# 21 of 36 modulation blocks as row-summed products on VectorE

**Trace summary.** How to read it: one execution, slowest core, us unless ns; L and a number is a source line. 1 busy time by engine, 2 the same in 40 slices (tenths; PEclk the granted TensorE clock), 3 DMA queues, 4 the chain that set the end, 5 groups by cost and what they waited for, 6 DMA issues and landing times.

```text
span 2784.0 us, 59491 instructions
## 1 busy us (share of the span) xinstructions
PE 2708.9 (97%) x23696; PEld 2595.9 (93%) x23696; DVE 1814.2 (65%) x2505; ACT 1340.9 (48%) x1872; POOL 800.4 (29%) x768
## 2 busy tenths in 40 slices
PE   6999999999999999999999999999999999999999
PEld 4999999999999999999976998999889999987999
DVE  4755746787647557567466765766876666588764
ACT  3434434445445444444445444445764454477543
POOL 1322412124314224134001330321743223046330
PEclk9999999999999999999999999999999999999999
DMA  8766666575666766666621454565325655641554
GB/s 313 259 249 213 242 240 215 200 254 204 243 237 220 247 207 228 240 220 240 244 78 61 159 182 158 184 201 192 130 78 195 202 179 192 202 156 62 179 191 158
DMA packets 151712, 546.44 MB, mean 196 GB/s; under 512 B 16688, under 2 KB 20576, under 8 KB 151136
## 3 DMA queue, kind: packets, MB, share of 16 engines
q1 hardware_dynamic: 147632, 534.84, 55.8%
q10 hardware_dynamic: 3888, 8.86, 0.9%
HBM read 541.80 MB, written 1.84 MB: 195 GB/s over the span
## 4 chain that ended last, share of the span: by engine, by line
PE 89%; DVE 7%; ACT 2%; issue 1%; DMA 1%; ACTq 1%; SPq 0%; DVEq 0%
PE ps L414 28%; PE ps L416 27%; PE ps L415 27%; PE ps L441 2%; DVE w_lo L394 2%; DMA modraw<-wmod 1%; PE ps L825 1%; PE ps L809 1%; PE ps L798 1%; ACT w_hi L386 0%; ACTq L1562 0%; DVE xT L1956 0%; DVE h_lo L1606 0%; DVE xT L1972 0%; PE ps L893 0%
## 5 line engine op out<-in xcount | busy, mean ns | idle before, releaser
L394 DVE TENSOR_TENSOR w_lo<-raw,w_hi 128x1024 fp32r<-128x1024 f32 x874 | 1128.6, 1308 | 601.1 <-ACT w_hi L386 599.5
L414 PE MATMUL ps<-h_hi,w_hi 128*128 128x256 f32 (+1 forms) x4928 | 1383.8, 281 | 25.6 <-DVE h_lo L1606 13.0
L415 PE MATMUL ps<-h_lo,w_hi 128*128 128x256 f32 (+1 forms) x4928 | 1366.6, 277 | 0.0
L416 PE MATMUL ps<-h_hi,w_lo 128*128 128x256 f32 (+1 forms) x4928 | 1366.0, 277 | 0.0
L386 ACT ACTIVATE w_hi<-raw 128x1024 fp32r<-128x1024 f32 x874 | 894.5, 1053 | 482.1 <-PE ps L416 477.9
L414 PEld LDWEIGHTS ps<-h_hi,w_hi 128*128 128x128 f32 x4928 | 927.9, 188 | 47.3 <-issue 27.8
L415 PEld LDWEIGHTS ps<-h_lo,w_hi 128*128 128x128 f32 x4928 | 929.6, 189 | 0.8
L416 PEld LDWEIGHTS ps<-h_hi,w_lo 128*128 128x128 f32 x4928 | 928.9, 189 | 0.0
L2270 POOL CAST u_hi<-ut 128x256 fp32r<-128x256 f32 (+1 forms) x258 | 246.8, 957 | 1296.6 <-DVE ut L1764 738.4
L414 PE MATMUL ps<-u_hi,w_hi 128*128 128x256 f32 (+1 forms) x2064 | 575.4, 279 | 0.5 <-DVE ut L1658 0.2
L415 PE MATMUL ps<-u_lo,w_hi 128*128 128x256 f32 (+1 forms) x2064 | 570.0, 276 | 0.0
(11 more groups left out here) (317 smaller groups left out, 1747.3 us busy)
## 6 DMA issues: line engine op xcount, KB each, us to landing
raw<-wst SPq DMA_DIRECT2D x874, 512.0 KB, 3.7
modraw<-wmod SPq DMA_DIRECT2D x132, 512.0 KB, 5.3
headraw<-wmod SPq DMA_DIRECT2D x12, 512.0 KB, 10.0
mtab<-mixtabs ACTq DMA_DIRECT2D x2, 1673.5 KB, 7.0
xT<-xin ACTq DMA_DIRECT2D x2, 1024.0 KB, 23.2
atab<-attabs ACTq DMA_DIRECT2D x1, 1024.0 KB, 5.9
out<-xT SPq DMA_DIRECT2D x1, 1024.0 KB, 4.8
skew<-sqb ACTq DMA_DIRECT2D x1, 768.0 KB, 3.3
```

Of the source, the lines that this page charges most:

```text
L394: dve.tensor_tensor(w_lo[:, s, :], raw[:, s, :], w_hi[:, s, :], ALU.subtract).then_inc(S("lo_ready"), 1)
L414: pe.matmul(psum, wh, hi, start=start, stop=False)
L415: pe.matmul(psum, wh, lo, start=False, stop=False)
L416: return pe.matmul(psum, wl, hi, start=False, stop=stop)
```

**Timings so far.**

| | before |
|---|---|
| median of 3 runs | 2788.02 us (2786.2 to 2788.61) |
| profiled execution, its own time | 2785.79 us |
| its span in the profile | 2784.0 us |
| granted TensorE clock, mean | 0.996 |
| TensorE busy | 2708.9 us, 97% |
| VectorE busy | 1814.2 us, 65% |
| ScalarE busy | 1340.9 us, 48% |
| GpSimd busy | 800.4 us, 29% |
| chain that ended last | TensorE 89%, VectorE 7%, ScalarE 2% |
| VectorE busy in 760 to 790 us, within a dn stage | 13.41 of 30.00 us |

**Task.**

```python
mx = (silu(c) @ w_mod[i] + b_mod[i]).reshape(B, N_MOD, 1, D).transpose(1, 0, 2, 3)
mz = (silu(c_ctx) @ w_mod[i] + b_mod[i]).reshape(N_MOD, D)
...
def adaln_in(x, g, shift, scale):
    return rmsnorm(x, g) * (1 + scale) + shift
def adaln_out(x, y, g, gate, weight):
    return x + weight * gate * rmsnorm(y, g)
```

**Modification.** Blocks 4 to 7, 11, 12 and 16 to 20 stay on TensorE, at other places for some. The other 21 (8 to 10, 13 to 15, 21 to 35) are loaded with the outputs on the partitions, and VectorE multiplies each 128 x 1024 tile with `silu(c)` and then `silu(c_ctx)`, which lie as the same row on all partitions, and sums along the row (`accum_out`). Blocks 28 to 35 are made for x alone. That is 13 x 8 + 8 x 4 = 136 such operations, two a position in the dn stages 1, 3, 9 and 11, one or two in stage 13, and one at some or all positions of the rest. The two rows are loaded in the head by ScalarE's queue, ahead of the wait for `c`. The tile `biasA` holds one of the rows until stage 15, so its own load moves from stage 1 to there.

```diff
-MOD_AT = [(0, 3), (0, 7), (0, 11), (0, 15), (0, 19), (1, 3), (2, 5), (2, 12), (2, 19), (3, 5), (4, 2), (4, 6),
...
+MOD_AT = {4: (0, 3), 5: (0, 7), 6: (0, 11), 7: (0, 15), 11: (2, 4), 12: (2, 11), 16: (4, 2), 17: (4, 6), 18: (6, 1),
+          19: (6, 5), 20: (8, 5)}
...
+    tail = [(19, 1), (20, 1), (21, 1)]
+    full = [(k, 2) for k in range(10)] + [(10, 1)]
+    for n, places in [(0, tail), (1, full), (2, tail), (3, full), (8, tail), (9, full), (10, tail), (11, full),
+                      (12, tail), (13, [(k, 2) for k in range(2)] + [(k, 1) for k in range(2, 11)]),
+                      (14, [(k, 1) for k in (0, 2, 3, 16, 17, 18, 19, 20, 21)]), (15, [(k, 1) for k in range(11)]),
+                      (16, [(k, 1) for k in range(4)])]:
...
+        def dot(dve, m, q, v):
+
+            n = DOT_NUMBER[m, q, v]
+            if n == 0:
+                dve.wait_ge(S("rows_ready"), 2)
+            if v == 0:
+                dve.wait_ge(S(f"mod_landed{q}"), 64 + 16 * (m - 3))
+            column = 4 * m + q
+            chunk = modraw[:, q, :].rearrange("p (a t) -> p a t", a=4)
+            products = chunk
+            if v < vectors_of(m) - 1:
+                products = sq[:, :, :].rearrange("p a (b t) -> p (a b) t", b=2)
+                if n >= 2:
+                    dve.wait_ge(S("dotted"), n - 1)
+            dve.scalar_tensor_tensor(products, chunk, 1.0, (c_row, biasA)[v][:, :, :], ALU.mult, ALU.mult,
+                                     accum_out=MOD[:, m // 18, column % 72, v:v + 1]).then_inc(S("dotted"), 1)
+            if q == 3 and v == vectors_of(m) - 1:
+                dve.wait_ge(S("dotted"), n + 1)
+                target = MOD[:, :, :, :].rearrange("p l n v -> p (l n) v")[:, 4 * m:4 * m + 4, 0:v + 1]
+                b = VEC["bmod"] + 4 * m
+                dve.tensor_tensor(target, target, vec[:, b:b + 4].unsqueeze(2).broadcast_to([P, 4, v + 1]),
+                                  ALU.add).then_inc(S("mod_added"), 1)
+                dve.wait_ge(S("mod_added"), 2 * m - DOT_BLOCKS.index(m) + 1)
+                coefficients(dve, m, v + 1)
...
             def load_mod(m, q):
-                if m >= 4:
-                    sp.wait_ge(S("mod_summed"), m)
-                sp.dma_start(mod_tile(m, q), wmod[m, q]).then_inc(S(f"mod_landed{m % 4}"), 16)
+                if m >= 4 and m - 1 in PE_BLOCKS:
+                    sp.wait_ge(S("mod_summed"), PE_BLOCKS.index(m - 1) + 1)
+                elif m >= 4:
+                    sp.wait_ge(S("dotted"), DOT_NUMBER[m - 1, q, vectors_of(m - 1) - 1] + 1)
+                sp.dma_start(mod_tile(m, q), wmod[m, q]).then_inc(S(f"mod_landed{m if m < 4 else q}"), 16)
...
             act.dma_start(bupt[64:80, :, :], bup).then_inc(S("small_loaded"), 16)
+            act.dma_start(c_row[:, :, :].rearrange("p a t -> p (a t)"), crow[0:1, :].broadcast_to([P, D])).then_inc(S("small_loaded"), 16)
+            act.dma_start(biasA[:, :, :].rearrange("p a t -> p (a t)"), crow[1:2, :].broadcast_to([P, D])).then_inc(S("small_loaded"), 16)
             act.wait_ge(S("c_loaded"), 32)
...
                     lo_upto(dve, d + k + 1 + LEAD)
                     if k % 2:
                         position_dve(c, k // 2)
+                    else:
+                        for m, q, v in DOT_POS.get(c["pos"] + k // 2, ())[:-1]:
+                            dot(dve, m, q, v)
```

More of the change, by code:

```diff
@@ L68, with dot_places, vectors_of @@
 POSITIONS = dict(gu=FC, dn=FC // 2, cin=DC, cout=DC // 2, qkv=4)
-MOD_AT = [(0, 3), (0, 7), (0, 11), (0, 15), (0, 19), (1, 3), (2, 5), (2, 12), (2, 19), (3, 5), (4, 2), (4, 6),
-          (6, 1), (6, 5), (8, 3), (8, 9), (8, 15), (9, 0), (9, 6), (10, 3), (10, 12), (11, 0), (11, 7),
-          (12, 6), (12, 15), (13, 2), (13, 9), (14, 6), (14, 12), (14, 18), (15, 3), (15, 8)]
+MOD_AT = {4: (0, 3), 5: (0, 7), 6: (0, 11), 7: (0, 15), 11: (2, 4), 12: (2, 11), 16: (4, 2), 17: (4, 6), 18: (6, 1),
+          19: (6, 5), 20: (8, 5)}
+HEAD_BLOCKS = (0, 1, 2, 3)
+PE_BLOCKS = HEAD_BLOCKS + tuple(sorted(MOD_AT))
+DOT_BLOCKS = tuple(m for m in range(MODS) if m not in PE_BLOCKS)
+ONE_VECTOR_FROM = 28
+def dot_places():
+    tail = [(19, 1), (20, 1), (21, 1)]
[4 more added lines that the diff above has]
+                      (16, [(k, 1) for k in range(4)])]:
+        for k, count in places:
+            for _ in range(count):
+                yield n, k
+def vectors_of(m):
+    return 1 if m >= ONE_VECTOR_FROM else 2
+DOTS = [(m, q, v) for m in DOT_BLOCKS for q in range(4) for v in range(vectors_of(m))]
+DOT_STAGE = list(dot_places())
+DOT_NUMBER = {dot: n for n, dot in enumerate(DOTS)}
 def make_first():
-    stages, weights, mod_pos, mod_unit = [], [], {}, {}
+    stages, weights, mod_pos, mod_unit, dot_pos = [], [], {}, {}, {}
     at = dict(dense=0, pos=0, ffn=0, hid=0, conv=0, chain=1, post=0, wide=0)
@@ L96, in stage @@
         c["post"] = at["post"]
-        for m, (s, p) in enumerate(MOD_AT):
+        for m, (s, p) in MOD_AT.items():
             if s == n:
-                mod_pos[at["pos"] + p] = m + 4
-                mod_unit[m + 4] = at["dense"] + (3 if kind == "cin" else 2) * (p + 1)
+                mod_pos[at["pos"] + p] = m
+                for q in range(4):
+                    mod_unit[m, q] = at["dense"] + (3 if kind == "cin" else 2) * (p + 1)
+        for dot, (s, p) in zip(DOTS, DOT_STAGE):
+            if s == n:
+                dot_pos.setdefault(at["pos"] + p, []).append(dot)
+                mod_unit[dot[:2]] = at["dense"] + 2 * (p + 1)
         weights.extend(units)
@@ L132, in make_first @@
     stages[-1]["hz"] = newest[1]
-    return stages, weights, mod_pos, mod_unit, at, b + 12
-FIRST, WEIGHTS, MOD_POS, MOD_UNIT, REACHED, NEXT_WEIGHT = make_first()
+    return stages, weights, mod_pos, mod_unit, dot_pos, at, b + 12
+FIRST, WEIGHTS, MOD_POS, MOD_UNIT, DOT_POS, REACHED, NEXT_WEIGHT = make_first()
 def make_plan():
@@ L221, with build @@
 NVEC = vec_columns()
-def build(nc, xin, wst, wmod, cvec, vecs, ctabs, attabs, mixtabs, bup, relb, onehot, out):
+def build(nc, xin, wst, wmod, cvec, crow, vecs, ctabs, attabs, mixtabs, bup, relb, onehot, out):
     es = ExitStack()
@@ L300, in build @@
             modraw = sb("modraw", [P, 4, D], F32, c1)
+            c_row = sb("c_row", [P, 4, T], F32, c1)
         with ExitStack() as c1:
@@ L432, in mod_block @@
         def mod_block(pe, m):
[L434 to L438, removed]
+            if m < 4:
+                pe.wait_ge(S(f"mod_landed{m}"), 64)
+            else:
+                if m == 4:
+                    pe.wait_ge(S("init"), 2)
+                else:
+                    pe.wait_ge(S("coef_ready"), m)
+                for q in range(4):
+                    pe.wait_ge(S(f"mod_landed{q}"), 64 + 16 * (m - 3))
             for q in range(4):
@@ L445, in mod_evacuate @@
         def mod_evacuate(act, m):
[L447 to L450, removed]
+            n = PE_BLOCKS.index(m)
+            act.wait_ge(S("mod_summed"), n + 1)
+            if n >= 2:
+                act.wait_ge(S("mod_turned"), n - 1)
+            act.activation(modb[:, n % 2, :], ps[:, mod_sum_bank(m), 0:T], ACT.Copy).then_inc(S("mod_evac"), 1)
         def mod_turn(pe, m):
-            pe.wait_ge(S("mod_evac"), m + 1)
+            at = PE_BLOCKS.index(m)
+            pe.wait_ge(S("mod_evac"), at + 1)
             if 2 <= m < 4:
@@ L457, in mod_turn @@
             for n in range(2):
-                mm = pe.transpose(mod_turned(m)[:, P * n:P * (n + 1)], modb[:, m % 2, P * n:P * (n + 1)], ident)
+                mm = pe.transpose(mod_turned(m)[:, P * n:P * (n + 1)], modb[:, at % 2, P * n:P * (n + 1)], ident)
             mm.then_inc(S("mod_turned"), 1)
         def mod_finish(dve, m):
-            l, j = m // 18, m % 18 // 2
-            part = j // 3
-            dve.wait_ge(S("mod_turned"), m + 1)
+            n = PE_BLOCKS.index(m)
+            dve.wait_ge(S("mod_turned"), n + 1)
             halves_of = mod_turned(m).rearrange("p (c a h r) -> p a c h r", c=2, a=2, h=2)[:, :, :, :, 0:2]
@@ L471, in mod_finish, with coefficients @@
             dve.tensor_tensor(target, halves_of[:, 0], bias, ALU.add).then_inc(S("mod_added"), 1)
[L472 to L475, removed]
+            dve.wait_ge(S("mod_added"), m + n + 1)
+            dve.tensor_tensor(target, target, halves_of[:, 1], ALU.add).then_inc(S("mod_added"), 1)
+            dve.wait_ge(S("mod_added"), m + n + 2)
+            coefficients(dve, m, 2)
+        def coefficients(dve, m, vectors):
+            l, j = m // 18, m % 18 // 2
+            part = j // 3
             g = VEC["g1"] + (l * 6 + 2 * part) * DC
             at = j * DC
-            for v in range(2):
+            for v in range(vectors):
                 if m % 2 == 1 and j % 3 == 1:
@@ L485, in mod_finish @@
                                                    ALU.mult, ALU.mult)
-                elif v == 1:
+                elif v == vectors - 1:
                     ins = dve.memset(spare[:, 0:1], 0.0)
```

(35 more changed lines are left out.)

**Effect.** Run time went down by 1.5%.

The change made the kernel faster: 2744.82 us (median of four runs, 2742.54 to 2745.96) against 2787.67 us, a ratio of 0.9846 with a 95% interval of 0.9829 to 0.9863. That is 42.9 us.

The account below looks back on a forecast made before the run. The prediction took TensorE to bound the kernel where the change acts. From 2788 us it took 51 us for the blocks and added 3 us for delayed chains and 4 us in the head: 2744 us, range 2730 to 2768 us.

Parts of the forecast that it names:

- the chain: In the gu and qkv stages: products on VectorE that delay the chain, put at 3 us added.
- the head: In the head: two more loads before silu in ScalarE's queue, estimated to add 4 us.
- the forecast 51: On TensorE's path: 21 modulation blocks at 2.4 us each leave it, 51 us less.
- A block costs TensorE about 2.4 us: In TensorE's stream: 1.93 us for a block's 16 matmuls and some 0.5 us for its two transposes.
- A product of 1024 elements takes 1.3 us with its accumulator read: On VectorE: two units and two products need 5.2 us a position, against 5.4 us on TensorE; it just fits.
- The row sum might run at half rate: Rival in dn stages: products of 2.3 us, four stages lose about 12 us each, near 2792 us; slower by over 0.2%: 0.08.

**Why the prediction was right.**

It said 2744 us, and the change measured 2744.82 us. The main cause was the one forecast: TensorE is the engine that sets the pace, and 21 modulation blocks left its stream at 2.32 us each, 48.7 us (the stages that held them fell by 48.9 us); the work that replaces them runs on VectorE beside it. Two other terms were mis-sized, the chain by 2.9 us too little and the head by 2.9 us too much, and the 2 us by which the blocks brought less than the forecast 51 were made up by a slow stretch that happened to be missing. So the cause was right, and that the time came out within 1 us of the forecast is luck.

- *A block costs TensorE about 2.4 us, 1.93 us of it for the 16 matmuls.* Right. A dn stage that lost two blocks went from 64.48 to 59.84 us. The rest was read wrongly in detail: the two transposes were put at 0.5 us, and they take 0.14 us themselves; another 0.25 us lies in the units after the block and after the transposes, which start slowly. It is in good part a price of the break and not of the matmuls alone: with 15 of the 16 matmuls taken out of the 21 blocks, the kernel before gave back 27.9 us; in the dn stage that is 1.31 us a block, and 1.01 us a block stayed.
- *A product of 1024 elements takes 1.3 us with its accumulator read, so two of them and two w_lo operations just fit into a position of 5.4 us.* Right. The product took 1.22 us and the read 0.08 us; from start to start a product and a w_lo take 2.3 us together. With all 136 products left out, every dn stage kept its 59.84 us, so they cost nothing there. There was also more room than "just fits": with 40 products more in four dn stages, VectorE was busy for 98% of one of them, and the stages with the ones behind them got only 3.3 us longer.
- *The row sum might run at half rate, 2.3 us, and bring 2792 us.* It did not; the 1.22 us decide it. The Trainium skill lists such a halving, for the scalar_tensor_tensor layout with two non-bf16 sources in SBUF (Vector Engine (DVE) Microarchitecture Reference, section 7, "Points that are easy to get wrong"). This trace differs: two float32 sources in SBUF with a row sum took 1216 ns for 1024 elements, as long as the w_lo subtraction in the same stretch (1.22 us), and less than four times the 481 ns that the same operation takes for 256 elements without a row sum.
- *3 us for products that delay the chain in the gu and qkv stages.* The place was right, the size too small: the gu stages lost nothing, the qkv stage 5.9 us. Two of its four products stand in front of steps that TensorE waits for, and its two waits grew from 2.51 to 3.63 us and from 0.47 to 2.02 us, 2.67 us. In the same stage two stretches at a granted clock of 0.50 appeared, each behind one of these waits, which account for the rest, about 1.6 us each. With the four products moved into the dn stage ahead, the waits were back at 2.51 and 0.48 us, one of the two stretches was gone, the stage took 116.37 us against 114.80 us before, and the kernel 2740.9 us. That the products lengthen the waits is shown; that they cause the slow stretches is not: with them moved, one still came behind the wait of 2.51 us, and the kernel before had none behind an equal wait.
- *4 us in the head for two more loads ahead of silu.* Too much. The issues took 0.78 and 0.66 us; they were not held, as the issue of another table ahead of them had been for 12.18 us. The first weight unit started 1.09 us later.
- *Not in the sum:* the input stage of the convolution for z, which has two blocks on TensorE before and after, fell by 1.6 us. It had a stretch at half clock before and none after; with the four products of the qkv stage moved it had one again, so it comes and goes with the change in place.

The sum as measured, by the traces: -48.9 (the stages that lost the blocks, 21 x 2.33) + 5.9 (qkv) + 1.1 (head) - 1.6 (convolution) + 0.3 (all behind qkv) = -43.2 us, the difference of the two spans.

**What to carry to other kernels.**

Where one engine's stream sets the pace, the price of a small piece of other work in it is the distance between the main instructions on either side, and the slower restart behind it; read it as the difference between a unit with the piece and one without, and not from the length of the piece's rows. Work that moves to an engine with room is free in a stage where that engine runs ahead of the one that sets the pace, and costs its length, and perhaps a stretch at half clock behind the wait, where the pace-setter waits for a chain over that engine. So place it stage by stage: of 136 products here, those that stood in the qkv stage's chain were the ones that cost something.

**What the runs showed of the hardware.**

A wait on TensorE can cost twice. The granted clock of the changed kernel in the qkv stage, in windows (columns as above):

```profile
1350.00:1360.90 10.90, 7.27 (x65) 7.07 (x64) 8.64 (x14) 4.48 (x6) 2.55 (x2) 1.00 0.28 96
1360.90:1364.30 3.40, 3.40 (x19) 3.40 (x18) 3.17 (x3) 1.42 (x3) 0.00 (x0) 0.50 0.21 60
1364.30:1384.80 20.50, 18.48 (x144) 17.79 (x144) 13.48 (x21) 7.37 (x12) 0.00 (x0) 1.00 0.29 93
1384.80:1388.20 3.40, 3.40 (x10) 2.69 (x9) 0.00 (x0) 0.57 (x2) 0.00 (x0) 0.50 0.03 7
```

TensorE was idle for 3.63 us until 1360.21 us and for 2.02 us until 1383.92 us, and behind either wait the clock was at 0.50, that is 1.2 in place of 2.4 GHz, while TensorE was fully busy. Such a stretch does not come each time. Before the second convolution input stage TensorE was idle for 2.25 us in the kernel before and in the changed one; the window behind that wait, of the kernel before:

```profile
527.40:530.80 3.40, 3.40 (x17) 3.40 (x18) 0.00 (x0) 0.00 (x0) 0.00 (x0) 0.50 0.36 136
```

and of the changed kernel:

```profile
518.80:522.20 3.40, 3.40 (x29) 3.40 (x30) 0.00 (x0) 0.00 (x0) 0.00 (x0) 1.00 0.41 141
```

The stage took 74.88 us with the slow stretch and 73.27 us without it. In the run whose four qkv products were moved into stage 15 the same stage had it again, with 74.93 us, and stage 8 took 127.02 in place of 125.42 us with another one. So one such stretch is worth 1.6 us here, and two runs of one kernel can differ by it: the seven runs of the kernel before lay between 2783.3 and 2792.0 us, at mean clocks of 0.996 to 0.993. The Trainium skill says that a gate passes only some of the clock's pulses, by how busy TensorE has been recently (TensorE: Matmul & The Clock Gate, Part 1, "What's actually happening"); the stretches behind idle waits agree with that. The length of the last wait alone does not decide it: in the qkv stage, where the wait was 2.51 us in the kernel before and in the run with the four products moved, only the second had a slow stretch behind it; and in the run that made a third product in the positions of four dn stages, whose waits in the qkv stage were 3.64 and 2.02 us, as in the changed kernel, one slow stretch of 6.8 us lay around the end of the first wait and none behind the second:

```profile
1364.80:1371.60 6.80, 5.88 (x26) 5.79 (x27) 3.58 (x4) 3.39 (x7) 0.00 (x0) 0.50 0.34 95
1390.60:1394.00 3.40, 3.40 (x16) 3.01 (x17) 0.65 (x1) 1.45 (x2) 0.00 (x0) 1.00 0.02 5
```

What decides whether one comes after a given wait was not found out here.
